# A gated feed-forward on Trainium2: the products down of a tile pair in two halves

## The edit

`up` takes the sides that it projects, and `down` the units that it computes. In the loop the first ten units stand behind the gate's projection of tile 2q+2, the other ten behind its value's. On VectorE the first ten sums stand together behind the gate's taps and the split of the next gate's weights; the other ten are placed among the value's taps.

```diff
-            def up(j):
-                for s in range(2):
+            def up(j, sides=(0, 1)):
+                for s in sides:
...
-            def down(q, last=False):
+            def down(q, last=False, units=range(UNITS)):
...
-                for m in range(UNITS):
+                for m in units:
...
                 up(q * 2 + 1)
-                up(q * 2 + 2)
-                down(q)
+                up(q * 2 + 2, (0,))
+                down(q, units=range(UNITS // 2))
+                up(q * 2 + 2, (1,))
+                down(q, units=range(UNITS // 2, UNITS))
...
-                m = 0
                 sums = UNITS if u == 0 and not (isinstance(q, int) and q == 0) else 0
+                m = sums // 2
+                for early in range(m):
+                    accumulate(q - 1, early)
                 for i in range(TAPS + 2):
                     if m < sums:
                         accumulate(q - 1, m)
```

## The computation

```python
D_MODEL, D_FF, CONV_W = 1024, 2816, 3

def dwconv(h, w, b):
    ch = h.shape[-1]
    y = lax.conv_general_dilated(h, w[:, None, :], window_strides=(1,),
                                 padding=((CONV_W // 2, CONV_W // 2),),
                                 dimension_numbers=('NWC', 'WIO', 'NWC'),
                                 feature_group_count=ch)
    return y + b

def conv_ffn(h, w_up, w_conv, b_conv, w_down):
    z = dwconv(h @ w_up, w_conv, b_conv)
    g, val = jnp.split(z, 2, axis=-1)
    return (jax.nn.silu(g) * val) @ w_down
```

## Where the time went without the edit

| | |
|---|---|
| time, median of 3 runs | 3519.77 us (3516.98 to 3520.86) |
| the profiled execution: its time, its span | 3518.36 us, 3516.6 us |
| PE, DVE, ACT busy over the span | 3207.4, 2135.8, 1323.2 us |
| window of 84 us in the loop (1277 to 1361 us): PE, DVE, ACT busy | 83.56, 39.70, 16.61 us |
| granted TensorE clock in that window | 1.00 |
| matmuls of down waiting for a sum (L129 on L2386), 1040 to 1980 us | 13.0 us, 17 times, longest 4.6 us |
| one sum on VectorE (L2386), mean | 689 ns |

### Its profile

The page is one execution under the profiler, slowest core; times in us unless marked ns, Lnnn a source line. Parts: engine busy times, 40 slices in busy tenths (PEclk is TensorE's granted clock), DMA queues, the critical chain, the costliest instruction groups (busy, mean ns, idle before and its releaser), DMA issues. The chain is left out here.

```text
span 3516.6 us, 48831 instructions
## 1 busy us (share of the span) xinstructions
PE 3207.4 (91%) x17344; PEld 2559.6 (73%) x17344; DVE 2135.8 (61%) x2992; ACT 1323.2 (38%) x2043; POOL 1118.7 (32%) x1153
## 2 busy tenths in 40 slices
PE   6989779997979999999999598899997789999997
PEld 4877357775868888888887487777776678888885
DVE  4654457776545444444445665577775677777777
ACT  3432356664332121112112343366663333333332
POOL 1433235553110000000000243355551355565553
PEclk9999889998989999999999898999999899999998
DMA  6556710002321111111111654200004211111113
GB/s 232 192 187 238 296 71 31 20 33 106 114 72 48 36 36 36 42 36 36 37 47 40 229 192 161 72 29 23 31 18 153 90 48 51 54 54 51 54 54 114
DMA packets 194814, 304.38 MB, mean 87 GB/s; under 512 B 22950, under 2 KB 144814, under 8 KB 183430
## 3 DMA queue, kind: packets, MB, share of 16 engines
q1 hardware_dynamic: 192581, 302.04, 25.0%
q10 hardware_dynamic: 2113, 0.77, 0.1%
HBM read 234.58 MB, written 68.19 MB: 86 GB/s over the span
## 5 line engine op out<-in xcount | busy, mean ns | idle before, releaser
L129 PE MATMUL ff_dn<-ff_d_lo,ff_a_hi 128*128 128x512 f32 x792 | 318.5, 402 | 25.9 <-DVE ff_acc L2386 13.0
L130 PE MATMUL ff_dn<-ff_d_hi,ff_a_lo 128*128 128x512 f32 x792 | 311.4, 393 | 0.0
L131 PE MATMUL ff_dn<-ff_d_hi,ff_a_hi 128*128 128x512 f32 x792 | 311.2, 393 | 0.0
L1591 DVE TENSOR_REDUCE al_nmA<-al_S 128x1 f32<-128x1280 f32 x128 | 190.8, 1491 | 191.0 <-PE al_S L1492 190.5
L2240 POOL TENSOR_TENSOR ff_ms<-ff_ss,c_eps 128x1 f32<-128x1 f32 x10 | 10.3, 1030 | 913.7 <-ACT ff_t_gate L2349 913.7
L2386 DVE TENSOR_TENSOR ff_acc<-ff_dn,ff_acc 128x512 f32<-128x512 f32 x220 | 150.9, 689 | 175.8 <-PE ff_dn L131 175.6
L2969 DVE TENSOR_TENSOR h_acc<-ff_dn,h_acc 128x512 f32<-128x512 f32 x336 | 224.8, 689 | 3.9 <-PE ff_dn L131 0.9
L129 PEld LDWEIGHTS ff_dn<-ff_d_lo,ff_a_hi 128*128 128x128 f32 x792 | 149.8, 189 | 83.6 <-issue 30.2
L1738 ACT ACTIVATE al_prC<-al_S,al_nmC 128x1280 f32<-128x1280 f32 x128 | 170.2, 1330 | 79.4 <-DVE al_nmC L1595 79.0
L1725 ACT ACTIVATE al_prA<-al_S,al_nmA 128x1280 f32<-128x1280 f32 x128 | 170.4, 1331 | 74.5 <-DVE al_nmA L1591 74.4
L129 PE MATMUL ff_z_gate<-h_hT,up_u_hi 128*128 128x512 f32 (+1 forms) x528 | 187.8, 356 | 8.9 <-DVEq L2355 8.9
(11 more groups left out here) (391 smaller groups left out, 8589.5 us busy)
## 6 DMA issues: line engine op xcount, KB each, us to landing
ac_m_wm<-in_w_mod_dram SPq DMA_DIRECT2D x24, 1024.0 KB, 8.4
up_u_raw<-in_w_up_dram SPq DMA_DIRECT2D x44, 512.0 KB, 3.9
ff_d_raw<-in_w_down_dram SPq DMA_DIRECT2D x44, 512.0 KB, 3.4
hT_d<-fr_hs SPq DMA_DIRECT2D x20, 1024.0 KB, 5.3
st_hs<-hT_d SPq DMA_DIRECT2D x20, 1024.0 KB, 6.4
kv_m_wm<-in_w_mod_dram SPq DMA_DIRECT2D x16, 1024.0 KB, 5.9
q_d<-fr_qs SPq DMA_DIRECT2D x18, 512.0 KB, 2.7
q_d<-fr_qs SPq DMA_DIRECT2D x36, 256.0 KB, 3.0
```

The source lines that it names most:

```text
L129: e.matmul(out, w[0], x[1], start=start, stop=False)
L130: e.matmul(out, w[1], x[0], start=False, stop=False)
L131: return e.matmul(out, w[0], x[0], start=False, stop=stop)
L1591: e.tensor_reduce(nmA[:, n % 2:n % 2 + 1], S[:, 0, 0:NK], AX, ALU.max, negate=True).then_inc(maxA, 1)
```

## On the chip

The edit cost 2.0% of the run time.

The changed kernel takes 3588.24 us (median of 4 runs, 3586.54 to 3588.93) against 3519.13 us (4 runs, 3516.98 to 3520.86): 69 us slower, ratio 1.0198, 95% interval 1.0186 to 1.0211.

The account below looks back on a forecast made before the run. TensorE was taken to set the loop's time, about 84 us per round of two tiles. 3519.8 + 47 (standing still) + 10 (lower clock) gave about 3576 us, range 3562 to 3592; clock loss in each round gave 3588.

Parts of the forecast that it names:

- The pause: Layer 0 feed-forward loop, start of the first down units: TensorE stands still about 4.75 us a round, 47 us in ten.
- nothing would give it back: Rest of the loop: TensorE has no slack, so its lost time is not recovered later; the 47 us stay.
- VectorE takes the sums only when its earlier instructions are done: VectorE in the loop: the first sum stands behind the gate's taps and the split, ending near 1351.55.
- the operands would be no obstacle: Start of the first half of the down units: a_lo is ready at 1341.00, 3 us before the half starts.
- the clock: TensorE at its long wait: some 4 us at half speed lose 2 us, in about half of the rounds, 10 us.
- The way to the other side: VectorE reaches the first sum within two units, sparing the old small waits: about 3508 us; faster by over 0.2%, chance 0.03.
- 13 us of small waits: TensorE's small waits under the old interleaving of sums and taps, 13 us in all; the second half keeps that interleaving.

## Looking back

### Why the prediction was right

The forecast was 3576 us with a range of 3562 to 3592, slower; the time is 3588 us. The way and the main cause were right, one term was too small by half.

The main cause of the measured outcome: the first ten units of the products down now start as the gate's projection ends, and their two PSUM buffers are full after 2.7 us, but the first sum, which empties one, stands in VectorE's program behind ScalarE's evacuation of the gate, four taps and a split of weights. TensorE, which had no slack, stands still 4.7 us beyond its ordinary pace in each of ten rounds, 47 us, and runs its next matmuls at half the clock, about 22 us more. With the first sums taken out from behind taps and split and placed among them, the very first ahead of the taps, and TensorE's order left as changed, the kernel took 3524.5 us against 3518.7 before. With VectorE's order as changed and TensorE's put back, it took 3518.2 us.

- The pause was forecast at 4.75 us a round, 47 us in all, from where taps, split and first sum stood in the trace of before. It measured 4.7 us and 47 us in the trace, and a run whose pause was filled with repeated matmuls was 47.9 us slower than the kernel before.
- That nothing would give it back was right: the loop takes 70.0 us longer in the trace, and the whole kernel 69 us.
- That VectorE takes the sums only when its earlier instructions are done was taken from the order of the program. The trace bears it out: a unit was ready near 1184 us and the sum started at 1189.1 us, when the split ended. The Trainium skill, page "PSUM — Partial Sum Buffer", section "Engine vs sequencer instructions", says that VectorE's queue is strictly first in, first out; the trace agrees with that, with these 5 us.
- That the operands would be no obstacle was right: a_lo was done 3 us before the half started, before and after the change.
- The step that was mis-sized is the clock: "Some 4 us at half speed lose 2 us; I count that in about half of the rounds, 10 us." The 2 us were right on average (about 22 us in ten rounds), but the clock fell in every round, not in half of them. The prediction gave no reason for the half: the one wait of this length in the trace before (4.6 us) had lowered the clock too. Filling the pause with repeated matmuls gave back 21.7 us (3588.2 to 3566.6 us). With the clock counted in each round the prediction's own sum gave 3588 us, the measured time.
- The Trainium skill, page "TensorE: Matmul & The Clock Gate", section "HAM oscillation — how this bites in real kernels", describes a loop whose waits between bursts of matmuls drop the clock again and again, so that every burst begins slow. This trace agrees, with slow matmuls behind the pause in ten of ten rounds; there the waits were for transfers, here for a sum on another engine.
- The way to the other side, that VectorE reaches the first sum within two units and the small waits shrink, did not come about. Its gain was taken from 13 us of small waits, and that was misread: of the 13.0 us that matmuls waited for sums in the kernel before, only 3.5 us lie in the loop, and one wait of 4.6 us behind it. The loop's own loss shows in the pace: the first ten units of a round took 14.84 us and the last ten 13.61. Even with the sums placed early this was not spared: the halves took 14.20 and 14.84 us, and the kernel was 0.17% slower than before.

### What to carry to other kernels

When work of the busiest engine is moved earlier, look up what the engine that empties its buffers does at that moment: the buffers cover only their own fill time (here two units, 2.7 us), and whatever stands ahead of the first emptying in that engine's program becomes a wait in each round. Move the emptying together with the filling, or leave both. Price a pause of TensorE of some 5 us at more than its length: in this loop each cost about 2 us of clock on top.

### What the runs showed of the hardware

Pauses of equal length did not cost the clock equally. From the second round on, gaps of 4.93 to 4.94 us were followed in turn by 12 or 13 matmuls and by 7 matmuls at the lower level. The half-rounds that hold the pause took 21.0 to 21.3 us and 19.9 to 20.1 us in turn, against 18.5 us where the pause was filled with repeated matmuls, so a pause cost 2.5 to 2.8 us or 1.4 to 1.6 us of clock. Why they alternate no run shows. And added matmuls on TensorE, inside a wait, made the kernel 21.7 us faster than the same wait spent idle (3566.6 against 3588.2 us).
